# Six w_ada items on TensorE with silu(c) stationary in four column groups, and sums of squares between the products

## The chip, the cores and the metric

The kernel runs on one core of a Trainium2 chip. The metric is the device time of one execution in microseconds (us); the time before is the median of three runs.

## The reference, cut to what matters

Two layers of a decoder trunk work on x (256 tokens, 1024 channels, float32) and one condition vector c of 1024. Each layer does:

```
mod = silu(c) @ w_ada[l] + b_ada[l]          # w_ada[l] is 1024 x 6144
shift1, scale1, gate1, shift2, scale2, gate2 = split(mod, 6)
h  = rms_norm(x, g_norm1) * (1 + scale1) + shift1
...                                           # input projection, convolution and
merged = ...                                  # sparse attention, gated and merged
x  = x + gate1 * (merged @ w_out)
h2 = rms_norm(x, g_norm2) * (1 + scale2) + shift2
x  = x + gate2 * mixture_of_experts(h2)       # 32 experts, two per token
```

## The kernel before

Activations are kept with channels on the partitions: xT and hT are 128 x 8 chunks x 256 tokens. SyncE's queue loads all weights in one written order. The mixer's weights come as items of 2 MB (1024 x 512) into a ring of six regions; an item is loaded once the item six places before it has been used. Behind them come 32 experts of 3 MB in five slots that overlap the ring. The first expert's slot waits for the merged branches, the next four for the last ring items that lie under their slots, and from the sixth on each waits until the expert five places before it has been used.

A third of w_ada's columns for one sub-layer (2048 of 6144) is four items, `("ada", layer, third, quarter)`. The order of layer 0 (`mixer_items`) is: the four items of its own third 0; KVI, early 0, Q, early 1, early 2, CA, early 3 (early is third 1); CB, G0 to G3; late 0 (third 2), the two branch output matrices, late 1 to 3, the two halves of w_out; then the four items of layer 1's third 0, called next here. Layer 1 has no third 0 of its own to load.

An item can be used in two ways. VectorE (`ada_item`, L1200 to L1204) multiplies its eight row chunks of 128 x 512 by the column of silu(c) and adds them into a partial tile; TensorE then sums the partial's partitions with a column of ones (`sum_modulation`), in products of one column. TensorE can also use an item alone (`whole_ada_item`): the weights are stationary, 64 columns at a time, and one column of silu(c) moves. Before, two items, quarters 1 and 3 of layer 0's third 0, are used that way, and all others by VectorE. VectorE adds b_ada (`keep_modulation`, L1211) and makes the gain (L1214).

The norm: ScalarE squares xT in four pairs of chunks into hT (L972), TensorE sums each over the partitions with a matrix of ones (`sum_squares`, L596), ScalarE takes the root (L975), VectorE the reciprocal (L1219) and the product (L1221), and ScalarE (L980) and VectorE (L1233) apply gain and shift to four chunks each. After it, in the mixer, come the projection blocks (`run_block`, L530 and L536), in the order KVI, Q, CA and so on. VectorE in the meantime uses the early items and rotates the indexer's and the heads' q and k (L1259 to L1290), which TensorE transposes (L480) behind the CA block. At the mixer's end eight output products (L717) go into PSUM, with `sum_modulation` of the late third behind the fourth; VectorE adds them to xT (L1445) once it is through its items, and the second norm and the router (L471) follow. `keep_warm` (L477) issues products whose result nobody reads.

At the layer's end the experts' outputs are put back in token order by eight products (L892), VectorE adds them to xT (L1647), and the next layer's first norm begins.

A matrix product in float32 is two pairs of weight load and matmul in the profile.

Of the kernel before, what the change touches and what calls it, by code (L numbers as in the profile page):

```python
# [140 lines left out]
PE_ADA = [("ada", 0, 0, 1), ("ada", 0, 0, 3)]  # L141
# [18 lines left out]
def trunk_kernel(nc, w, constants, out):  # L160
    with ExitStack() as ctx:
# [21 lines left out]
        silu_c = sb("silu_c", [P, DC])  # L183
# [69 lines left out]
        made = ex("made").rearrange("p (c s) -> p c s", c=DC)  # L253

# [88 lines left out]
        x_turned, vec_turned, vec_kept, silu_c_ready = sem("x_turned"), sem("vec_turned"), sem("vec_kept"), sem("silu_c_ready")  # L343
        dve_step = sem("dve_step")
# [13 lines left out]
        OWN = ("item_used", "ada_used", "pe_ada_used", "mod_summed", "x_ready", "block_kept", "xe_ready", "gate_up_kept",  # L358
# [106 lines left out]
        def _(pe):  # L465
# [31 lines left out]
            for l in range(DEPTH):  # L497
# [3 lines left out]

                n_ada = 4 - len(PE_ADA) if l == 0 else 0

# [36 lines left out]
                def sum_modulation(bank, partial, used, nth=range(4)):  # L540

                    for at, quarter in enumerate(nth):
                        pe.wait_ge(*s.ada_used.at(used - len(nth) + 1 + at))
# [4 lines left out]
                    last.then_inc(s.mod_summed.sem, 1)  # L548

                def whole_ada_item(bank, which):  # L550

                    i = mixer_items(l).index(which)
                    pe.wait_ge(silu_c_ready, 1)
# [37 lines left out]
                def sum_squares(n):  # L591

                    for c in range(DC):
                        if c % 2 == 0:
                            pe.wait_ge(*s.sq_ready.at(4 * (n - 1) + c // 2 + 1))
                        last = mm(ps[:, 7, 0:T], ones, square[:, c, :], start=c == 0, stop=c == DC - 1)  # L596
                    last.then_inc(s.ssq_ready.sem, 1)

                sum_squares(1)
# [30 lines left out]
                sum_modulation(6, partial_early, n_ada + 4)  # L630
# [78 lines left out]
                for n in range(DC):  # L709
                    if n == 4:  # L710
                        sum_modulation(4, partial_late, n_ada + 8)
# [174 lines left out]
                for c in range(DC):  # L886
# [8 lines left out]
                    if c % 2:  # L895
                        last.then_inc(s.final_done.sem, 1)

# [10 lines left out]
        def _(pool):  # L908

            for l in range(DEPTH):  # L910
# [21 lines left out]
        def _(act):  # L932
            activate = nc.scalar.activation
            act.wait_ge(vec_kept, 2)
            activate(silu_c[:, :], row(0, "c"), ACT.Silu).then_inc(silu_c_ready, 1)
# [5 lines left out]
            for l in range(DEPTH):  # L941
# [763 lines left out]
```

## Time and profile before

| | us |
|---|---|
| median of 3 runs | 1012.75 (1010.68 to 1013.62) |
| profiled execution, its own time | 1014.54 |
| its span, first to last instruction | 1012.7 |
| TensorE matmul busy in it | 919.1 |
| VectorE busy | 493.9 |
| ScalarE busy | 222.4 |

The profile is of one execution. Busy times say how long an engine had work, not what set the end: that is read from the chain of waits and from the timeline of each stage. The mean granted TensorE clock over the span is 0.967 of full speed.

### The profile page before, as it was taken

How to read it: one execution, taken by the hardware profiler on the slowest of the kernel's cores; microseconds unless marked ns; L12 is line 12 of the kernel's file. 1: busy time of each engine (PE TensorE's matmuls, PEld its weight loads, DVE VectorE, ACT ScalarE, POOL GpSimd, SP SyncE). 2: the span in 40 equal slices, each digit the busy share in tenths (PEclk: the TensorE clock that was granted, in tenths of full speed). 3: DMA queues.
4: the chain of work that ended last, by engine and by line, in shares of the span. 5: the costliest groups of instructions: out<-in, count | busy, mean ns of one | idle time of the engine just before them, and what ended most of it. 6: DMA issues, size and time to landing. Idle time of an engine off the chain costs nothing.

```text
span 1012.7 us, 14812 instructions
## 1 busy us (share of the span) xinstructions
PE 919.1 (91%) x6072; PEld 637.1 (63%) x6072; DVE 493.9 (49%) x1081; ACT 222.4 (22%) x427; POOL 9.6 (1%) x20
## 2 busy tenths in 40 slices
PE   3799999999799999988889999999978999998886
PEld 3658788878755555444484787887876555544445
DVE  2578699799641111111148779989264111111113
ACT  2102232300312222211241213221032222221123
POOL 1000100000000000000000001000000000000000
PEclk9599999999799999999999998999989999999999
DMA  9999532479859999999994954343865999999971
GB/s 273 387 386 386 215 95 84 174 261 407 363 208 392 417 415 416 416 415 416 404 348 155 342 173 137 115 166 104 354 250 205 378 415 417 415 416 417 415 286 42
DMA packets 85832, 305.91 MB, mean 302 GB/s; under 512 B 4240, under 2 KB 6912, under 8 KB 69376
## 3 DMA queue, kind: packets, MB, share of 16 engines
q1 hardware_dynamic: 85344, 304.44, 77.1%
q0 software_dynamic: 416, 0.46, 0.6%
q8 instruction: 51, 0.84, 0.3%
q14 instruction: 21, 0.17, 0.0%
HBM read 303.84 MB, written 1.05 MB: 301 GB/s over the span
## 4 chain that ended last, share of the span: by engine, by line
PE 63%; SPq 12%; DVE 11%; DMA 9%; ACT 3%; issue 2%; DVEq 0%; ACTq 0%
PE ps L536 17%; PE ps L786 15%; PE ps L801 7%; DMA space<-in_w_up 7%; PE ps L530 5%; PE ps L480 5%; DVE space L1202 4%; SPq L449 4%; SPq L451 4%; PE ps L691 3%; SPq L455 3%; PE ps L717 3%; DMA space<-in_w_ada 2%; PE ps L471 2%; PE ps L766 2%
## 5 line engine op out<-in xcount | busy, mean ns | idle before, releaser
L786 PE MATMUL ps<-space,hT 128*64 128x256 f32 x2048 | 238.4, 386 | 28.0 <-DMA space<-in_w_up 24.0
L786 PEld LDWEIGHTS ps<-space,hT 128*64 128x64 f32 x2048 | 144.2, 138 | 106.5 <-DMA space<-in_w_up 29.4
L536 PE MATMUL ps<-hT,space 128*128 128x256 f32 x768 | 170.9, 384 | 0.0
L536 PEld LDWEIGHTS ps<-hT,space 128*128 128x128 f32 x768 | 146.8, 192 | 23.7 <-issue 3.6
L1575 DVE COPY space<-ps 128x256 f32<-128x256 f32 x64 | 27.2, 424 | 209.4 <-PE ps L786 209.4
L480 PEld LDWEIGHTS ps<-const,space 128*128 128x128 f32 (+1 forms) x564 | 64.6, 149 | 99.7 <-issue 86.2
L801 PE MATMUL ps<-space,rstd 128*64 128x512 f32 x512 | 124.0, 605 | 0.0
L480 PE MATMUL ps<-const,space 128*128 128x128 f32 (+1 forms) x564 | 98.4, 299 | 21.7 <-DMA space<-in_conv_w 11.6
L1069 ACT COPY space<-ps 128x512 f32 x64 | 37.7, 589 | 297.3 <-PE ps L480 297.3
L1202 DVE SCALAR_TENSOR_TENSOR space<-space,silu_c 128x512 f32<-128x512 f32 x132 | 99.2, 752 | 4.7
L1346 DVE SCALAR_TENSOR_TENSOR space<-space,taps 128x256 f32<-128x256 f32 x232 | 92.3, 478 | 0.0
L1581 DVE TENSOR_TENSOR rstd<-ps,std 128x128 f32<-128x128 f32 x64 | 18.7, 292 | 127.3 <-ACT std L1075 127.3
L717 PE MATMUL ps<-space 128*128 128x256 f32 x256 | 57.7, 382 | 3.4 <-DVE space L1428 3.4
L801 PEld LDWEIGHTS ps<-space,rstd 128*64 128x64 f32 x512 | 31.1, 136 | 47.2 <-issue 46.9
L717 PEld LDWEIGHTS ps<-space 128*128 128x128 f32 x256 | 48.0, 190 | 12.1 <-DVE space L1428 5.8
L530 PE MATMUL ps<-space,hT 128*128 128x512 f32 (+1 forms) x128 | 52.1, 569 | 2.9 <-ACT hT L980 2.9
L1078 ACT COPY space<-ps 128x512 f32<-128x512 f32 x64 | 37.5, 586 | 43.6 <-PE ps L801 43.6
L1572 DVE COPY hT<-space 128x512 f32 x64 | 27.3, 427 | 32.4 <-issue 19.6
L530 PEld LDWEIGHTS ps<-space,hT 128*128 128x128 f32 x128 | 24.8, 195 | 28.9 <-issue 28.4
L972 ACT ACTIVATE hT<-xT 128x512 f32<-128x512 f32 x16 | 9.8, 627 | 100.9 <-DVE xT L1445 94.8
L691 PE MATMUL ps<-space 128*128 128x256 f32 x128 | 28.8, 381 | 2.3 <-ACT space L1034 2.3
L701 PE MATMUL ps<-space 128*128 128x256 f32 x128 | 28.0, 379 | 0.0
(176 smaller groups left out, 760.3 us busy)
## 6 DMA issues: line engine op xcount, KB each, us to landing
space<-in_w_gate SPq DMA_DIRECT2D x64, 1024.0 KB, 18.6
space<-in_w_up SPq DMA_DIRECT2D x64, 1024.0 KB, 20.6
space<-in_w_down SPq DMA_DIRECT2D x64, 1024.0 KB, 18.5
space<-in_w_ada SPq DMA_DIRECT2D x24, 2048.0 KB, 15.2
space<-in_w_in SPq DMA_DIRECT2D x14, 2048.0 KB, 18.2
space<-in_w_out SPq DMA_DIRECT2D x4, 2048.0 KB, 7.9
space<-in_w_attn_out SPq DMA_DIRECT2D x2, 2048.0 KB, 8.5
space<-in_w_conv_out SPq DMA_DIRECT2D x2, 2048.0 KB, 9.0
```

The source lines that it names most:

```text
L449: sp.dma_start(gate_up_of(slot)[:, 0].rearrange("p c n -> p (c n)"), src("w_gate", "(p c) n -> p (c n)", c=DC)).then_inc(gate_up_in[l][slo ...
L451: sp.dma_start(gate_up_of(slot)[:, 1].rearrange("p c n -> p (c n)"), src("w_up", "(p c) n -> p (c n)", c=DC)).then_inc(gate_up_in[l][slot] ...
L480: return nc.tensor.transpose(dst, src, ident[0:n_rows, 0:n_rows])
L530: last = mm(ps[:, bank + t, 0:n], hT[:, c, t * P:(t + 1) * P], wt[:, c, :], start=c == 0, stop=c == DC - 1)
L536: last = mm(ps[:, bank + n // 2, (n % 2) * T:(n % 2 + 1) * T], wt[:, c, n * P:(n + 1) * P], hT[:, c, :], start=c == 0, stop=c == DC - 1)
L691: last = mm(ps[:, n // 2, (n % 2) * T:(n % 2 + 1) * T], wt[:, c, n * P:(n + 1) * P], attnT[:, c, :], start=c == 0, stop=c == 3)
L717: last = mm(ps[:, n // 2, (n % 2) * T:(n % 2 + 1) * T], wt[:, c, (n % 4) * P:(n % 4 + 1) * P], merged[:, c, :], start=c == 0, stop=c == DC ...
L786: last = mm(ps[g * BLK:(g + 1) * BLK, 0, 0:FE], xe[:, buffer, c, :], gate_up_of(slot)[:, g, c, :], start=c == 0, stop=c == DC - 1)
L801: last = mm(ps[half * BLK:(half + 1) * BLK, 2, :], hid[:, f, :], wt[:, f, half * 512:(half + 1) * 512], start=f == 0, stop=f == FC - 1)
L1069: return nc.scalar.copy(made[:, :, bass.ds(at, BLK)].rearrange("p (h c) s -> p h c s", h=2), ps[:, 3, :].rearrange("p (c h s) -> p h c s", ...
L1202: do(stt(out=acc, in0=wt[:, c, :], scalar=silu_c[:, c:c + 1], in1=acc, op0=ALU.mult, op1=ALU.add))
L1346: ins = stt(out=ca[:, c, :], in0=src, scalar=wt, in1=ca[:, c, :], op0=ALU.mult, op1=ALU.add)
```

## The change

Six items go to TensorE: all four of layer 0's third 0 and the last two of layer 1's third 0 (the last that layer 0 loads in its mixer). Their products are turned round. silu(c) is stationary, as a 128 x 32 tile per row chunk of which only the first column isn't zero, and the 512 columns of weights move. Chunk c goes to column group c % 4, so four groups of 32 output partitions of one PSUM bank each gather two chunks. ScalarE copies the bank to the partial tile (`keep_ada`), and `sum_modulation` sums it with ones as it does VectorE's partials. POOL zeroes the wide silu(c) first.

The sums of squares are split into four steps. The second norm's first three stand behind output products 3, 5 and 7, the first norm's of layer 1 behind final products 3, 5 and 7 of layer 0. VectorE updates the first pair of xT ahead of its last item, and the others after it. In layer 0 the ten warming products ahead of the second sum of squares go; the last step of the sum stands between the two items that TensorE uses.

```diff
-PE_ADA = [("ada", 0, 0, 1), ("ada", 0, 0, 3)]
+PE_ADA = [("ada", 0, 0, 0), ("ada", 0, 0, 1), ("ada", 0, 0, 2), ("ada", 0, 0, 3), ("ada", 1, 0, 2), ("ada", 1, 0, 3)]
+ADA_BANKS = (0, 1, 0, 1, 4, 6)
...
-        silu_c = sb("silu_c", [P, DC])
+        silu_c = sb("silu_c", [P, DC, QUAD])
...
-                    for i in range(4):
-                        n = 4 * which[3] + i
-                        for c in range(DC):
-                            last = mm_halves(ps[:, bank, n:n + 1], wt[:, c, i * P:(i + 1) * P], silu_c[:, c:c + 1],
-                                             start=c == 0, stop=c == DC - 1)
+                    if nth in (2, 3):
+                        pe.wait_ge(*s.pe_ada_kept.at(nth - 1))
...
+                    for c in range(DC):
+                        k = c % 4
+                        last = mm(ps[QUAD * k:QUAD * (k + 1), bank, :], silu_c[:, c, :], wt[:, c, :],
+                                  start=c < 4, stop=c >= 4)
                     last.then_inc(s.pe_ada_used.sem, 1)
...
                 if l == 0:
-                    for which in PE_ADA:
-                        whole_ada_item(2, which)
-                    sum_modulation(2, partial_first, n_ada, [q for q in range(4) if ("ada", 0, 0, q) not in PE_ADA])
+                    for p in range(4):
+                        sum_squares(s, 1, p)
+                    for which in PE_ADA[:3]:
+                        whole_ada_item(which)
+                    sum_modulation(2, partial_first, 0, 0, (0, 1, 2))
+                    keep_warm(6)
+                    whole_ada_item(PE_ADA[3])
+                    sum_modulation(2, partial_first, 0, 0, (3,))
...
+                    if n in (3, 5, 7):
+                        sum_squares(s, 2, (n - 3) // 2)
-                keep_warm(10)
-                sum_squares(2)
                 if l + 1 < DEPTH:
-                    sum_modulation(5, partial_next, n_ada + 12)
+                    whole_ada_item(PE_ADA[4])
+                    sum_squares(s, 2, 3)
+                    whole_ada_item(PE_ADA[5])
+                    sum_modulation(5, partial_next, l + 1, 0)
                 else:
+                    keep_warm(10)
+                    sum_squares(s, 2, 3)
                     keep_warm(8)
...
+                    if l + 1 < DEPTH and c in (3, 5, 7):
+                        sum_squares(sig[l + 1], 1, (c - 3) // 2)
+                if l + 1 < DEPTH:
+                    sum_squares(sig[l + 1], 1, 3)
...
+                def keep_ada(nth):
+
+                    act.wait_ge(*s.pe_ada_used.at(nth % len(PE_ADA) + 1))
+                    nc.scalar.copy(partial_of(PE_ADA[nth]), ps[:, ADA_BANKS[nth], :]).then_inc(s.pe_ada_kept.sem, 1)
...
+                    if l == 0 and n == 2:
+                        keep_ada(4)
                     act.wait_ge(*s.ssq_ready.at(n))
                     activate(std[:, :], ps[:, 7, 0:T], ACT.Sqrt, bias=eps, scale=1.0 / D).then_inc(s.std_ready.sem, 1)
+                    if l == 0:
+                        for nth in range(4) if n == 1 else (5,):
+                            keep_ada(nth)
...
                 if l + 1 < DEPTH:
                     ada_item(partial_next)
+                    update_x(0)
                     ada_item(partial_next)
+                else:
+                    update_x(0)
                 keep_modulation(l, 2, 4, summed + 2)
                 gains(1, SCALE2, "g_norm2").then_inc(s.gain_ready.sem, 1)
+                update_x(1)
...
+                    update_x(2)
...
+                update_x(3)
```

## Rows read from the trace of the kernel before

**Rows 1.** The page, chain that ended last, share of the span by engine.

```profile
PE 63%; SPq 12%; DVE 11%; DMA 9%; ACT 3%; issue 2%; DVEq 0%; ACTq 0%
```

**Rows 2.** The same chain in order of time: start us, us, what.

```profile
36.33 8.72 PE ps L471 x160
...
273.32 5.57 PE ps L766 x32
280.85 5.38 PE ps L786 x32
...
757.22 4.08 PE ps L766 x32
...
779.34 3.60 PE ps L786 x32
```

**Rows 3.** Timeline, layer 0's start: start us, us, engine, instruction, idle before.

```profile
26.33 5.13 PE L471 MATMUL ps<-silu_c,space 128*64 128x1 f32 x128
...
36.33 7.00 PE L471 MATMUL ps<-silu_c,space 128*64 128x1 f32 x128 [4.87 <-DMA space<-in_w_ada]
...
45.07 0.17 DVE L1211 TENSOR_TENSOR mod<-ps,vec 128x16 f32<-128x16 f32 x1 [7.87 <-PE ps L471]
...
46.22 26.78 PE L530 MATMUL ps<-space,hT 128*128 128x424 f32 x64 [1.19 <-ACT hT L980]
...
58.66 0.49 DVE L1200 TENSOR_SCALAR space<-space,silu_c 128x512 f32<-128x512 f32 x1 [4.81 <-DMA space<-in_w_ada]
...
74.16 1.36 DVE L1280 TENSOR_TENSOR space<-space 128x1152 f32<-128x1152 f32 x1 [0.96 <-ACT space L956]
```

**Rows 4.** Windows: length, busy by engine, clock, DMA share, GB/s.

```profile
59.50:73.00 13.50, 13.50 (x33) 6.04 (x32) 12.97 (x22) 0.84 (x2) 0.00 (x0) 1.00 1.04 386
...
258.00:262.00 4.00, 4.00 (x66) 3.93 (x67) 2.58 (x8) 1.26 (x3) 0.00 (x0) 0.50 1.04 423
```

**Rows 5.** Timeline, layer 0, from the rotation of q to the indexer.

```profile
84.69 0.23 DVE L1290 COPY space<-space 128x128 f32<-128x128 f32 x1
...
86.66 1.47 PE L480 MATMUL ps<-const,space 128*128 128x128 f32 x12
...
104.55 1.15 PE L574 MATMUL ps<-space 32*128 32x256 f32 x16
```

**Rows 6.** Timeline, the end of layer 0's mixer and its experts' first request.

```profile
230.42 2.03 PE L471 MATMUL ps<-const,space 128*64 128x1 f32 x64
230.68 0.48 DVE L1200 TENSOR_SCALAR space<-space,silu_c 128x512 f32<-128x512 f32 x1
...
232.38 14.08 PE L717 MATMUL ps<-space 128*128 128x256 f32 x64
...
248.69 3.22 DVE L1445 SCALAR_TENSOR_TENSOR xT<-ps,mod,xT 128x256 f32<-128x256 f32 x8
...
250.28 3.72 PE L596 MATMUL ps<-hT,const 128*128 128x256 f32 x16 [1.59 <-ACT hT L972]
...
257.18 2.08 ACT L980 ACTIVATE hT<-hT,mod,gain 128x256 f32<-128x256 f32 x4 [2.67 <-DVE hT L1221]
...
257.93 3.74 PE L471 MATMUL ps<-w_route,hT 128*64 128x36 f32 x64 [1.97 <-ACT hT L980]
...
286.24 0.33 SPq L449 DMA_DIRECT2D space<-in_w_gate  x1
```

**Rows 7.** The page's costliest groups: busy us, mean ns, idle before.

```profile
L801 PE MATMUL ps<-space,rstd 128*64 128x512 f32 x512 | 124.0, 605 | 0.0
...
L1069 ACT COPY space<-ps 128x512 f32 x64 | 37.7, 589 | 297.3 <-PE ps L480 297.3
```

**Rows 8.** Timeline, the end of layer 1's mixer.

```profile
733.38 2.40 PE L477 MATMUL ps<-const 128*128 128x128 f32 x20
...
735.61 3.62 PE L596 MATMUL ps<-hT,const 128*128 128x256 f32 x16
```

**Rows 9.** Timeline, end of layer 0: the next layer's sum of squares.

```profile
524.36 3.62 PE L596 MATMUL ps<-hT,const 128*128 128x256 f32 x16
```

More of the change, by code:

```diff
@@ L253, in trunk_kernel, with partial_of @@
         made = ex("made").rearrange("p (c s) -> p c s", c=DC)
+        def partial_of(item):
+            return (partial_first if item[1] == 0 else partial_next)[:, item[3], :]
         partial_first = mix("gates")[:, DC * T:].rearrange("p (i n) -> p i n", i=4)
@@ L538, in run_block, with sum_modulation @@
                     last.then_inc(s.item_used.sem, 1)
-                def sum_modulation(bank, partial, used, nth=range(4)):
-                    for at, quarter in enumerate(nth):
-                        pe.wait_ge(*s.ada_used.at(used - len(nth) + 1 + at))
+                def sum_modulation(bank, partial, ml, third, quarters=range(4)):
+                    for quarter in quarters:
+                        which = ("ada", ml, third, quarter)
+                        who, nth = used_by(mixer_items(l))[mixer_items(l).index(which)]
+                        pe.wait_ge(*(s.pe_ada_kept if who == "PE alone" else s.ada_used).at(nth))
                         for i in range(4):
@@ L588, in attention_unit, with sum_squares @@
                     last.then_inc(s.att_done.sem, 1)
[L591 to L595, printed above, removed]
+                def sum_squares(of, n, p):
+                    pe.wait_ge(*of.sq_ready.at(4 * (n - 1) + p + 1))
+                    for c in (2 * p, 2 * p + 1):
                         last = mm(ps[:, 7, 0:T], ones, square[:, c, :], start=c == 0, stop=c == DC - 1)
-                    last.then_inc(s.ssq_ready.sem, 1)
-                sum_squares(1)
+                    if p == 3:
+                        last.then_inc(of.ssq_ready.sem, 1)
                 if l == 0:
-                    for which in PE_ADA:
-                        whole_ada_item(2, which)
-                    sum_modulation(2, partial_first, n_ada, [q for q in range(4) if ("ada", 0, 0, q) not in PE_ADA])
+                    for p in range(4):
[6 more added lines that the diff above has]
+                    sum_modulation(2, partial_first, 0, 0, (3,))
                 else:
@@ L908, in _ @@
         def _(pool):
+            pool.memset(silu_c[:, :, :], 0.0).then_inc(silu_zero, 1)
             for l in range(DEPTH):
@@ L934, in _ @@
             act.wait_ge(vec_kept, 2)
-            activate(silu_c[:, :], row(0, "c"), ACT.Silu).then_inc(silu_c_ready, 1)
+            act.wait_ge(silu_zero, 1)
+            activate(silu_c[:, :, 0], row(0, "c"), ACT.Silu).then_inc(silu_c_ready, 1)
             for p in range(4):
@@ L1199, in ada_item @@
                     acc = partial[:, mixer_items(l)[i][3], :]
-                    do(ts(acc, wt[:, 0, :], silu_c[:, 0:1], None, ALU.mult))
+                    do(ts(acc, wt[:, 0, :], silu_c[:, 0, 0:1], None, ALU.mult))
                     for c in range(1, DC - 1):
-                        do(stt(out=acc, in0=wt[:, c, :], scalar=silu_c[:, c:c + 1], in1=acc,
+                        do(stt(out=acc, in0=wt[:, c, :], scalar=silu_c[:, c, 0:1], in1=acc,
                                op0=ALU.mult, op1=ALU.add))
-                    stt(out=acc, in0=wt[:, DC - 1, :], scalar=silu_c[:, DC - 1:DC], in1=acc,
+                    stt(out=acc, in0=wt[:, DC - 1, :], scalar=silu_c[:, DC - 1, 0:1], in1=acc,
                         op0=ALU.mult, op1=ALU.add).then_inc(s.ada_used.sem, 1)
@@ L1243, in _ @@
                 if l == 0:
-                    ada_item(partial_first)
                     summed = 1
@@ L1429, in _, with update_x @@
                        gates[:, 1, 2 * p:2 * p + 2, :], ALU.add).then_inc(s.merged_ready.sem, 1)
+                def update_x(p):
+                    if p % 2 == 0:
+                        dve.wait_ge(*s.out_done.at(p // 2 + 1))
+                    else:
+                        dve.wait_ge(*s.item_used.at(N_OUT + 1 + p // 2))
+                    for c in (2 * p, 2 * p + 1):
+                        ins = stt(out=xT[:, c, :], in0=ps[:, c // 2, (c % 2) * T:(c % 2 + 1) * T],
+                                  scalar=modulation(l, GATE1)[:, c:c + 1], in1=xT[:, c, :], op0=ALU.mult, op1=ALU.add)
+                    ins.then_inc(s.x_ready.sem, 1)
                 ada_item(partial_late)
@@ L1432, in _ @@
                     ada_item(partial_next)
+                    update_x(0)
                     ada_item(partial_next)
+                else:
+                    update_x(0)
                 keep_modulation(l, 2, 4, summed + 2)
                 gains(1, SCALE2, "g_norm2").then_inc(s.gain_ready.sem, 1)
+                update_x(1)
                 if l + 1 < DEPTH:
-                    ada_item(partial_next)
-                    ada_item(partial_next)
-                for c in range(DC):
-                    if c % 4 == 1 or c % 4 == 0:
-                        dve.wait_ge(*s.out_done.at(c // 4 + 1))
-                    else:
-                        dve.wait_ge(*s.item_used.at(N_OUT + 1 + c // 4))
-                    ins = stt(out=xT[:, c, :], in0=ps[:, c // 2, (c % 2) * T:(c % 2 + 1) * T],
-                              scalar=modulation(l, GATE1)[:, c:c + 1], in1=xT[:, c, :], op0=ALU.mult, op1=ALU.add)
-                    if c % 2:
-                        ins.then_inc(s.x_ready.sem, 1)
+                    update_x(2)
+                else:
+                    update_x(2)
+                update_x(3)
                 dve.wait_ge(*s.x_ready.at(8))
```

17 lines of the change are left out of this document (10 added, 7 removed).

## The prediction, made before the change was run

> **What bounds the kernel now.** I began with the page's chain of what ended last [rows 1]: TensorE holds 63% of it, the weight queue 12%, VectorE 11%. A stage that TensorE doesn't hold can give something only if what holds it is changed. Then I read the same chain in order of time at the places that the edit touches [rows 2], and the timeline around each of them.
>
> Layer 0's start: the 64 column products of one w_ada item are 128 instructions. The second such item begins only when its weights land, at 36.33 us, and takes 7.00; 32 instructions that add the partials follow, the modulation is read at 45.07, and the input projection starts at 46.22 [rows 3]. So here the end is set by the landing of the fourth item, and by 8.7 us of TensorE behind it. The DMA engines carry 386 GB/s in this stage, which is all they ever do here [rows 4]: landings don't come earlier.
>
> Behind it, VectorE is the second line. It waits for its second "early" item until 58.66, and has 0.96 us of idle before it starts q's RMS at 74.16 [rows 3]. It ends rotating q at 84.92; TensorE begins to transpose it at 86.66 [rows 5].
>
> Layer 0's end: VectorE's chain. It starts another item at 230.68, two more after it, and updates xT at 248.69; ScalarE squares it and TensorE's first sum of squares starts at 250.28, which is 1.59 us behind the update. The sum takes 3.72, and the router's products start at 257.93 [rows 6].
>
> The experts of layer 0: the sixth expert's weights are asked for at 286.24 [rows 6], when the first expert's weights have been used. From there to the end of the layer the queue is full, so a shift of the first expert moves everything behind it by the same amount, so long as the five experts ahead have landed.
>
> **The price of an item in the new form.** Eight products with silu(c) as 32 stationary columns and 512 moving columns, in four column groups. No row shows four column groups. The nearest is the experts' down product: 512 moving columns in two groups of 64, 512 instructions in 124.0 us, 0.242 each, so 0.97 per pair of products (two instructions each) [rows 7]. If four groups run together, an item is two rounds, 1.9 us; if only two do, four rounds, 3.8. Another near row is the indexer's: 16 instructions, 256 columns in four groups of 32 rows, in 1.15 us from first start to last end [rows 5]. Eight such products one at a time would take 3.7, since the sum of squares is eight of 256 columns in 3.72 [rows 6]. So four row groups do overlap, about threefold with the last one's tail counted. I take 1.9, and keep 3.8 as the upper bound. The lower bound, 1.7, is the same two rounds without that tail.
>
> This row can be set beside the Trainium skill, "TensorE: Matmul & The Clock Gate", Part 3 (Packing small matmuls): it gives a measured 3.07 times for four row tiles and 2.38 times for three column tiles. The trace agrees on the row tiles. By 3.07 on four column groups an item would be an estimated 2.2 to 2.4 us, and the sum below would come out about 0.7 worse.
>
> **Layer 0's start, step by step.** TensorE is through the sum of squares at 26.33. Items one and two are there and take 3.8, to 30.1; the third lands about 31 (5.4 us ahead of the fourth: 2.1 MB at 386 GB/s), done by 33; their sums, 48 instructions, take 1.5 (64 take 2.03 [rows 6]), six warming products 1.4 (20 instructions take 2.40 [rows 8]), to about 36. The fourth lands at 36.33: 1.9, a copy out of PSUM 0.6 [rows 7] with 0.1 of handover, 0.5 for 16 small sums, modulation at about 39.4 instead of 45.07. At half clock (before, the small instructions from 36.33 took 0.055 each, 7.00 for 128, against 0.032 at the end of the layer) 3.8 + 0.7 + 0.9 give 41.7. So 3.3 to 5.6 us earlier. The four items that VectorE and TensorE shared are now TensorE's alone; VectorE gains nothing by that, as it waited 7.9 us for the modulation anyway [rows 3].
>
> What is late next: the CA block's weights. From 58.66 two more items of 2.1 MB come ahead of its end, 10.8 us, so 69.5. Its product takes 14, to 83.5. VectorE's "early" items come when they land, so it is through the third at 73.2 as before, and only its 0.96 idle can go: q is rotated at 83.96 rather than 84.92. TensorE's transposes go from 86.66 to about 84.0. **Gain 2.6**, whichever clock the fourth item meets; later stages (indexer, attention, convolution) all follow TensorE's blocks, with VectorE idle 1 us or more at its waits for them. ScalarE's four copies of 0.6 lie in its 18 us of waiting.
>
> **Layer 0's end.** VectorE is relieved of two items of 5.9 us (the 18.0 us from 230.68 to 248.69 are three). It updates the first quarter of xT at 230.68, does the last item of the layer, then the rest. But the sums of squares now stand between the products. TensorE ends its first four at 230.42 and must wait for the first square until 230.68 + 1.59 = 232.3. From there it has: two sums 0.9, modulation sums 2.0, two products 7.0, 0.9, two products 7.0 (14.08 for four [rows 6]), 0.9, an item 1.9, and the last 0.9: ends 253.9, where before ended 254.0. So what the VectorE items held is now held by TensorE. The last item's products end at 255.8; the 64 small sums 2.0, in which the copy of 0.6 lies, give 257.8 against 257.93. **Gain 0.1.** With 3.8 an item: sum of squares at 255.8, last item 259.6, copy and sums to 261.5, a loss of 3.5. The squares' standard deviation, the copy behind it and the shift on ScalarE fit in the 3.2 that it had between (254.0 to 257.18 [rows 6]).
>
> A rule against this: the Trainium skill, "TensorEngine Tiling (Array Packing)", PSUM Bottleneck, warns that tiling doesn't speed up the evacuation. Here the copy is 0.6 us and mostly lies beside sums, so the term stays.
>
> The queue: the third expert's weights now wait for the item at 253 instead of 242.9, the fourth's for 255.8 instead of 248.9. Three experts are 9.4 MB, 23 us, done by 279, 7 us before 286.24. Hidden; each further us up to 7 too. SP's other waits are for items used earlier or at the same time.
>
> **From layer 0 to layer 1.** Before, the squares were summed in one run of 3.62 directly behind the last products, starting 524.36 [rows 9]. Two of the four pairs now stand ahead of the last products' end, which moves from 524.4 to 526.2. The last pair needs the last products, an update and a square, 1.6 to 1.7: it starts at 527.9 and ends at 528.8, before 528.0. The third pair only fills that wait. **Loss 0.85.**
>
> **Layer 1's end.** The work of TensorE is the same and only ordered anew: ten warming products stand ahead of the last pair, 2.40 [rows 8], which covers its 1.6. **0.** VectorE had done its updates early there.
>
> POOL's memset and the wider silu(c) at the start lie ahead of the weights' landing: 0.
>
> **Sum**: -2.6 - 0.1 + 0.85 = -1.85 us. It is made against the profiled execution, 1014.5 us by its own time with a span of 1012.7; the runs' median is 1012.75, so I carry over the difference only: 1010.9.
>
> **Rivals.**
> A. Four groups run only two at a time. The items are 3.8 each: 26.33 + 3 x 3.8 + 1.5 + 1.4 = 40.6, then 3.8 + 0.7 + 0.5 = 45.6, 0.5 later than before, so the 2.6 is gone; at the end +3.5; with the 0.85, +4.9: 1017.6. The change loses from about 3 us an item, and more than 3 us from about 3.5. For it: two groups are all that the experts' rows show. Against: the four row groups. Chance 0.17.
> B. The clock. Behind the router of layer 0 TensorE is at half clock for stretches: from 258 to 262 the granted clock is 0.50 [rows 4], the first sort takes 5.57 against 4.08 in layer 1, the first expert's product 5.38 against 3.60 [rows 2]. Before it stood 64 one-column sums and an idle stretch; now the last item's wide products stand there. If the clock holds, 3.3 us more are gained: 1007.6. Against: the later idle stretches in the routing stay as they are. Chance 0.2.
> C. The start's gain doesn't reach the experts, because a landing or VectorE's rotation takes it all: +0.75, 1013.5. For it: only 0.96 us of idle stand in VectorE's line. Against: TensorE had 1.7 of slack over it. Chance 0.13.
> My forecast 0.45, its own range 1009 to 1013; 0.05 for what I don't see.
>
> **Numbers.** The three runs of before lie 2.9 us apart, so 0.3%, 3 us, is about what a measurement tells from no change. Faster by more: B and the lower edge of mine, 0.26. Slower: A and some of the unseen, 0.2. Within: 0.54. The range reaches from B (a little under, 1007) to a little short of A, where an item takes some 3.6: 1016.5.
>
> **What would show it.** An item's 16 instructions in about 1.9 us; input projection at 41 to 43; transposes of q near 84, with TensorE waiting for VectorE; TensorE idle about 1.8 us behind the first half of the output product of layer 0; its sum of squares ending 2.6 earlier than before, not more; layer 1's start losing 0.85 of the lead. The prediction is wrong if an item takes over 3 us, or if layer 0's first expert starts more than 4 us earlier.

## The result and the profile after

| | before | after |
|---|---|---|
| median, us | 1012.75 (1010.68 to 1017.44, 7 runs) | 1007.17 (996.37 to 1008.12, 7 runs) |
| span of the profiled execution | 1012.7 | 1005.5 |
| mean granted clock | 0.967 | 0.983 |
| TensorE busy | 919.1 | 912.9 |
| VectorE busy | 493.9 | 471.0 |

The ratio is 0.9923, with a 95% interval of 0.9897 to 0.9949. The kernel became 0.8% faster. The forecast was 1010.9, 1.85 us faster, within a range of 1007 to 1016.5; a chance of 0.26 stood on a gain of more than 3 us, 0.54 on no change clear of 3 us. The median lies just inside the lower edge, but a gain clear of the noise was measured and none was forecast, so it missed. The clock in the table is that of one execution each: the other six of after have 0.972 to 0.986, so its rise isn't a property of the change.

First the page of after, the shares of the chain that ended last, to be set beside [rows 1]: hardly anything moves. A change of 7 us in 1000 isn't found in shares.

```profile
PE 64%; DVE 12%; DMA 10%; SPq 8%; ACT 3%; issue 2%; DVEq 0%; ACTq 0%
```

So I followed how far after is ahead of before at events that both have. The timeline of after at layer 0's start, beside [rows 3] and [rows 5]:

```profile
36.40 1.92 PE L571 MATMUL ps<-space,silu_c 128*32 128x512 f32 x16 [1.85 <-issue]
...
39.70 0.17 DVE L1248 TENSOR_TENSOR mod<-ps,vec 128x16 f32<-128x16 f32 x1 [8.83 <-PE ps L478]
40.85 27.05 PE L536 MATMUL ps<-space,hT 128*128 128x424 f32 x64 [1.20 <-DMA space<-in_w_in]
57.70 0.49 DVE L1237 TENSOR_SCALAR space<-space,silu_c 128x512 f32<-128x512 f32 x1 [4.20 <-DMA space<-in_w_ada]
68.11 14.05 PE L542 MATMUL ps<-hT,space 128*128 128x256 f32 x64 [0.21 <-DMA space<-in_w_in]
...
82.69 0.23 DVE L1325 COPY space<-space 128x128 f32<-128x128 f32 x1
83.06 1.96 PE L487 MATMUL ps<-const,space 128*128 128x128 f32 x16 [0.90 <-DVE space L1325]
```

The last item takes 1.92 as forecast, and the input projection starts 5.4 earlier. But look at the "early" item at 57.70: VectorE begins it when it lands, and it lands 0.96 earlier than before, though its place in the queue is the same. The input projection's 5.4 belong to this one trace: the fourth item starts at 36.40 here, behind 1.85 us of idle, and at 34.01 in e2's trace of the same kernel. The view of the item's own line gives count, then shortest, median and longest duration in ns:

```profile
L571 PE MATMUL ps<-space,silu_c x64: 589/592/617, 25.9 to 37.7; 128*32 128x512 f32 x64
```

16 instructions of 592 ns are 9.5 us of work in 1.92 us. At 0.97 for a round of products that run together, as the prediction priced it, that is two rounds of four and not four rounds of two.

The same timeline at layer 0's end, beside [rows 6]:

```profile
228.22 1.13 PE L607 MATMUL ps<-hT,const 128*128 128x256 f32 x4 [1.77 <-ACT hT L1004]
229.28 3.21 PE L478 MATMUL ps<-const,space 128*64 128x1 f32 x64
232.41 9.22 PE L733 MATMUL ps<-space 128*128 128x256 f32 x32
...
242.33 7.07 PE L733 MATMUL ps<-space 128*128 128x256 f32 x32
...
250.19 1.92 PE L571 MATMUL ps<-space,silu_c 128*32 128x512 f32 x16
...
253.22 0.47 ACT L1009 ACTIVATE std<-ps,const 128x256 f32<-128x256 f32 x1 [0.45 <-PE ps L607]
257.11 2.94 PE L478 MATMUL ps<-w_route,hT 128*64 128x36 f32 x64
...
274.17 0.77 PE L787 MATMUL ps<-sorter,hn_rounded 128*128 128x256 f32 x2 [6.25 <-issue]
```

TensorE waits 1.77 us for the first square. Behind that wait the 64 small sums take 3.21 rather than 2.03, and 32 instructions of the output product 9.22 rather than the 7.07 that the next 32 take. The windows show why (columns as in [rows 4]): the granted clock is 0.72 and then 0.54 of full speed, so a good part of both stretches runs at the lower of its two levels, 1.2 GHz.

```profile
228.00:232.00 4.00, 3.78 (x62) 3.40 (x64) 3.82 (x6) 0.16 (x1) 0.00 (x0) 0.72 1.05 410
232.00:237.00 5.00, 5.00 (x22) 4.12 (x21) 2.41 (x6) 0.63 (x1) 0.00 (x0) 0.54 1.03 429
258.00:262.00 4.00, 3.88 (x64) 3.47 (x64) 3.11 (x16) 1.77 (x4) 0.00 (x0) 1.00 1.01 416
```

Collected, us by which after is ahead of before: input projection 5.4, q's transposes 3.6, standard deviation of layer 0's second norm 0.8 (254.03 against 253.22), first sort -0.85, last expert weights of layer 0 landed 3.4, layer 1's first norm 2.2, its second norm 3.2, last expert weights of layer 1 landed 6.4, end 7.2. "Lead" is used for this number from here on. Part of the -0.85 is an accident of this trace: VectorE had the tile for the first sort ready at 270.80, 1.6 earlier than before (272.42), but TensorE began only 3.4 after that, at the end of 6.25 us of idle for which the profile names no cause (`issue`); in before and in e2 it began 0.9 after VectorE was ready. So at the first expert the edit shows no gain, and then 3 to 4 us are gained twice, over two stretches of experts whose code nobody touched. In the chain those stretches wait for the weight queue; in after the products that use the last weights start at

```profile
494.02 3.67 PE ps L807 x32
...
972.94 3.67 PE ps L807 x32
```

against 497.41 and 979.37 in the chain of before. One window over experts in the full stream, 310 to 400 us, first before, then after:

```profile
310.00:400.00 90.00, 90.00 (x647) 46.42 (x646) 16.01 (x42) 18.97 (x42) 0.00 (x0) 1.00 1.02 416
```

```profile
310.00:400.00 90.00, 90.00 (x646) 46.38 (x644) 16.00 (x42) 18.97 (x42) 0.00 (x0) 1.00 1.02 424
```

The busy times agree within 0.04 us and the clock is full in both; the last column differs: 416 and 424 GB/s. 27 experts of 3.146 MB are 85 MB, which is 204.2 us at 416 and 200.3 at 424: 3.9 us a layer, about what the landings gain. TensorE's busy share says nothing of it.

### The profile page after: what moved, and what is told of

It reads as the page before. It is cut to its first block, busy times and chain, and to the rows that moved or that the text cites. A ratio compares the mean times of both kernels' runs of the same rounds, so it can differ in the third digit from the quotient of the medians.

```text
span 1005.5 us, 14521 instructions
## 1 busy us (share of the span) xinstructions
PE 912.9 (91%) x5936; PEld 621.5 (62%) x5936; DVE 471.0 (47%) x1049; ACT 225.9 (22%) x433; POOL 9.9 (1%) x21
## 4 chain that ended last, share of the span: by engine, by line
PE 64%; DVE 12%; DMA 10%; SPq 8%; ACT 3%; issue 2%; DVEq 0%; ACTq 0%
PE ps L542 16%; PE ps L807 15%; PE ps L822 8%; DMA space<-in_w_up 7%; PE ps L487 5%; PE ps L733 4%; DVE space L1239 4%; SPq L456 3%; PE ps L707 3%; SPq L458 3%; PE ps L536 3%; SPq L462 2%; DMA space<-in_w_ada 2%; PE ps L787 2%; PE ps L607 2%
## 5 line engine op out<-in xcount | busy, mean ns | idle before, releaser
L807 PE MATMUL ps<-space,hT 128*64 128x256 f32 x2048 | 235.0, 382 | 22.5 <-DMA space<-in_w_up 18.5
L1239 DVE SCALAR_TENSOR_TENSOR space<-space,silu_c 128x512 f32<-128x512 f32 x108 | 81.2, 752 | 3.8
L733 PE MATMUL ps<-space 128*128 128x256 f32 x256 | 60.1, 392 | 3.4 <-DVE space L1463 3.4
L536 PE MATMUL ps<-space,hT 128*128 128x512 f32 (+1 forms) x128 | 52.4, 571 | 2.9 <-ACT hT L1017 1.7
L536 PEld LDWEIGHTS ps<-space,hT 128*128 128x128 f32 x128 | 24.8, 195 | 29.1 <-issue 27.5
L707 PE MATMUL ps<-space 128*128 128x256 f32 x128 | 28.8, 381 | 2.3 <-ACT space L1071 2.3
L991 ACT ACTIVATE space<-ps 128x1024 f32<-128x1024 f32 x8 | 8.2, 1024 | 88.4 <-PE ps L542 88.4
```

Of the source, the lines that this page charges most:

```text
L536: last = mm(ps[:, bank + t, 0:n], hT[:, c, t * P:(t + 1) * P], wt[:, c, :], start=c == 0, stop=c == DC - 1)
L707: last = mm(ps[:, n // 2, (n % 2) * T:(n % 2 + 1) * T], wt[:, c, n * P:(n + 1) * P], attnT[:, c, :], start=c == 0, stop=c == 3)
L733: last = mm(ps[:, n // 2, (n % 2) * T:(n % 2 + 1) * T], wt[:, c, (n % 4) * P:(n % 4 + 1) * P], merged[:, c, :], start=c == 0, stop=c == DC ...
L807: last = mm(ps[g * BLK:(g + 1) * BLK, 0, 0:FE], xe[:, buffer, c, :], gate_up_of(slot)[:, g, c, :], start=c == 0, stop=c == DC - 1)
L1239: do(stt(out=acc, in0=wt[:, c, :], scalar=silu_c[:, c, 0:1], in1=acc, op0=ALU.mult, op1=ALU.add))
```

## Experiments

Three things could have moved the rate: the chip and the hour (drift), the edited instructions, or the place of the data. The diff touches no DMA, but it does touch what is allocated: silu(c) grows from 8 to 256 floats per partition, so every tensor behind it, the weight ring too, moves up by 248 floats, 992 bytes. The ring's first byte goes from 47392 (32 past a multiple of 256) to 48384 (a multiple of 256). e1 to e4 ask whether the rate comes again and which edit goes with the time; e5 to e8, and then e9 to e12, move the address and the edits apart.

e1 to e4 were measured together, and so were e5 to e8 and e9 to e12. "Before" ran beside each of the three groups; its medians were 1012.51, 1013.58 and 1012.32 us, so across groups the ratios are compared, not the medians. The rate is that of the window 310 to 400 us.

| run | what | ring at byte | median us (range, runs) | ratio, 95% | GB/s |
|---|---|---|---|---|---|
| e1 | before | 47392 | 1014.14 (1010.58 to 1019.24, 12) | 1.0010 [0.9991, 1.0030] | 416 |
| e2 | after | 48384 | 1007.60 (1000.92 to 1009.99, 9) | 0.9938 [0.9916, 0.9961] | 424 |
| e3 | only the start's four items | 48384 | 1002.38 (998.33 to 1008.44, 6) | 0.9892 [0.9857, 0.9926] | 424 |
| e4 | after, small sums first | 48384 | 998.15 (995.94 to 1000.23, 5) | 0.9848 [0.9821, 0.9874] | 424 |
| e5 | before, moved by 992 | 48384 | 1004.41 (1002.57 to 1007.27, 6) | 0.9911 [0.9889, 0.9933] | 424 |
| e6 | before, moved by 32 | 47424 | 1013.89 (1010.09 to 1017.23, 12) | 1.0005 [0.9988, 1.0021] | 417 |
| e7 | after, ring in the old place | 47392 | 1017.78 (1015.57 to 1021.38, 12) | 1.0046 [1.0028, 1.0063] | 416 |
| e8 | e4, next layer's first norm in one run | 48384 | 1000.71 (997.80 to 1004.95, 6) | 0.9873 [0.9847, 0.9899] | 424 |
| e9 | e3, ring in the old place | 47392 | 1014.46 (1009.66 to 1017.82, 12) | 1.0006 [0.9985, 1.0027] | 415 |
| e10 | e4, ring in the old place | 47392 | 1013.43 (1006.19 to 1016.59, 12) | 0.9991 [0.9967, 1.0014] | 416 |
| e11 | before, moved by 96 | 47488 | 1012.97 (1009.95 to 1017.29, 10) | 1.0007 [0.9987, 1.0026] | 415 |
| e12 | before, moved by 224 | 47616 | 1003.54 (1002.64 to 1004.33, 4) | 0.9903 [0.9872, 0.9935] | 424 |

**e1 and e2: before and after once more.** Nothing is edited.

> The kernel before, unchanged, for a second trace and for the spread of a comparison of equals. The two first traces differ most in the rate of the weight stream once it never pauses: 416 GB/s before, 424 after, and the lead of 7.2 us grows by 3.6 us in each layer's experts where nothing was edited. Theory 1, the rate belongs to the execution or the chip: this trace and that of the kernel after, taken on the same chip, show one rate, and 416 need not come back. Theory 2, the change raises the rate: this shows 416 from 310 to 490 us and the kernel after 424. The ratio to before should be 1.000 within 0.003.

> The kernel after, unchanged, on the same chip as the first. Theory 1: the ratio shrinks to what stands in the edited stages: lead 4.0 us at the output product of layer 0, 0.8 at its standard deviation, 2 to 3 at the first sort where the instruction stream doesn't hold TensorE, less 1.2 at the layer's end: 1 to 3 us faster, ratio 0.997 to 0.999. Theory 2: the ratio stays at 0.992, and the experts' stages hold most of it.

Before is at 1.001 of itself, after at 0.994, again with 416 and 424 GB/s. So drift of the chip or the hour isn't the cause.

**e3: only the start.** The four items of layer 0's third 0 go to TensorE in the new form; the sums of squares and VectorE's order at the end stay as before.

```diff
-PE_ADA = [("ada", 0, 0, 1), ("ada", 0, 0, 3)]
+PE_ADA = [("ada", 0, 0, 0), ("ada", 0, 0, 1), ("ada", 0, 0, 2), ("ada", 0, 0, 3)]
...
-        silu_c = sb("silu_c", [P, DC])
+        silu_c = sb("silu_c", [P, DC, QUAD])
```

> Only the four items of layer 0's start go to TensorE; the last two stay with VectorE and the sums of squares stand in one run each, as before. If the start carries the gain: lead of 3.6 to 4.0 us at the output product of layer 0, and all of it still there at the first sort and at the start of layer 1, so faster than the whole change in its own structure, 4 us against before (ratio 0.996). If the end of layer 0 carries it (theory B of the prediction, the clock behind the router): under 4 us, and the whole change is faster than this one.

1002.38: less code of the change and more gain than the whole of it. This kernel has the wide silu(c) too, so it can't tell the start from the address; e9 does that.

**e4: the small sums first.** To test that the idle 1.77 us and the clock behind it cost the end of layer 0, the sums that were ready anyway are put into the wait.

```diff
                 for n in range(DC):
-                    if n == 4:
-                        sum_modulation(4, partial_late, l, 2)
                     if n % 4 == 0:
                         wt = item(DC)
...
                         last.then_inc(s.out_done.sem, 1)
+                    if n == 3:
+                        sum_modulation(4, partial_late, l, 2)
                     if n in (3, 5, 7):
```

> The kernel after, with the 64 small sums of the late third placed ahead of the first step of the sum of squares, so that TensorE has work while the first square is made. In the trace of after TensorE idles 1.77 us there, then runs sums and products at half clock (3.21 for 64 sums against 2.03, 9.22 for two products against 7.07). If the idle and the clock are the loss: the standard deviation of layer 0 comes 1.8 us (idle alone) to 5 us (idle and clock) earlier than in the kernel after, and the time falls by 2 to 5 us against it. If a rival holds, that VectorE's last item or the first square decides: no more than 0.5 us.

The timeline of e4:

```profile
226.08 2.03 PE L478 MATMUL ps<-const,space 128*64 128x1 f32 x64
228.04 1.13 PE L607 MATMUL ps<-hT,const 128*128 128x256 f32 x4
229.01 7.07 PE L731 MATMUL ps<-space 128*128 128x256 f32 x32
...
251.56 3.23 PE L478 MATMUL ps<-w_route,hT 128*64 128x36 f32 x64
```

The idle time ahead of the sum of squares is gone, the sums take 2.03 again and the products 7.07, and the router starts 5.6 us earlier than in after (257.11) and 6.45 earlier than in e2 (258.01). 2 to 5 us were expected, and the median is 9.4 us under e2's. The two traces say where most of it is: the first sort is 7.2 earlier (266.21 against 273.38), and the first expert's products 8.3 (273.74 against 282.05), as the sort too takes 5.6 rather than 6.7 us.

**e5: before, with memory moved by 992 bytes.** No instruction differs from before.

```diff
         silu_c = sb("silu_c", [P, DC])
+        sb("unused", [P, 248])
```

> The kernel before with 248 unused floats per partition behind silu(c), so that the weight ring and all that lies behind it stand at the addresses that they have in the kernel after: the ring at byte 48384 of the partition instead of 47392, which is 32 past a multiple of 64 and of 256. Not one instruction is added or moved. Theory of the address: the weight stream goes from 416 to 424 GB/s in the experts and from 387 to 408 in the mixer's items, and the time falls by 6 to 8 us (two stages of experts at 3.6 us each and some of layer 0's start). Rival, the stream's rate follows from the edited instructions or from their number: 416 and 387, ratio 1.000.

1004.41, 9.2 us under before, where 6 to 8 were expected: a tensor that nobody uses is worth at least as much as the whole change (the intervals of e2 and e5 overlap). The windows of e5, over the experts and at the mixer's start, where the queue is full too:

```profile
310.00:400.00 90.00, 90.00 (x648) 46.41 (x646) 16.01 (x42) 18.98 (x42) 0.00 (x0) 1.00 1.02 424
...
35.00:55.00 20.00, 18.71 (x181) 13.87 (x182) 7.87 (x15) 2.07 (x4) 0.00 (x0) 0.61 1.05 406
```

And the second of them in before, 387 GB/s against 406:

```profile
35.00:55.00 20.00, 17.48 (x181) 13.36 (x182) 9.60 (x17) 2.07 (x4) 0.00 (x0) 0.65 1.04 387
```

So the "386 GB/s", "which is all they ever do here", was what they do at that address.

**e6, e11 and e12: which address.** As e5, with 8, 24 and 56 unused floats: the ring then starts 64 bytes past a multiple of 256, 128 past one, and at a multiple of 512.

```diff
         silu_c = sb("silu_c", [P, DC])
+        sb("unused", [P, 8])
```

(8 is e6; e11 has 24 and e12 has 56 in that place.)

> The same with 8 unused floats: the ring moves by 32 bytes, to 47424, a multiple of 64 but not of 256. If 64 bytes are what the writes want: 424 and 408 GB/s as with the 992 bytes, the same time. If it is 256 bytes: 416 and 387, no gain. If only some of the packets gain: between.

> The kernel before with 24 unused floats: the ring at 47488, a multiple of 128 but not of 256. If a multiple of 128 is enough: 424 GB/s in the experts and 1004 to 1005 us. If it takes 256, as the run at 47424 (a multiple of 64, no gain) leaves open: 416 GB/s and 1013.

> The kernel before with 56 unused floats: the ring at 47616, a multiple of 256 and of 512. If a multiple of 256 is what matters: the same as with 992 bytes (there the ring is at 48384, a multiple of 256 and not of 512), 424 GB/s and 1004 to 1005 us. If the gain at 48384 came from another object's address that moved with it: 416 GB/s and 1013.

The window over the experts in e6, in e11 and in e12:

```profile
310.00:400.00 90.00, 90.00 (x646) 46.38 (x644) 16.02 (x42) 18.99 (x43) 0.00 (x0) 1.00 1.02 417
```

```profile
310.00:400.00 90.00, 90.00 (x648) 46.41 (x646) 16.03 (x42) 18.98 (x42) 0.00 (x0) 1.00 1.02 415
```

```profile
310.00:400.00 90.00, 90.00 (x648) 46.38 (x644) 16.01 (x42) 18.98 (x42) 0.00 (x0) 1.00 1.02 424
```

Three bases that are no multiple of 256 give 415 to 417, the two that are give 424; 48384 is no multiple of 512, and 47616 gives the same, so 512 isn't needed. How far memory moved doesn't matter either: 224 bytes do what 992 do. All tensors behind silu(c) moved together, and the ring and the experts' slots are where the stream goes; that it is them and no other tensor wasn't tried apart.

The base isn't all of it. Until some 35 us the stream ran at the low rate in after, at the same base at which e4 ran at the high one. The window 15 to 35 us, after and then e4:

```profile
15.00:35.00 20.00, 16.85 (x134) 10.73 (x132) 4.25 (x5) 7.49 (x13) 0.20 (x1) 1.00 1.05 387
```

```profile
15.00:35.00 20.00, 17.26 (x142) 11.11 (x144) 4.25 (x5) 7.50 (x13) 0.20 (x1) 1.00 1.05 407
```

e2, the very same kernel as after, has 408 in this window; e3 has 379. From 35 to 55 us all seven traces at a multiple of 256 carry 405 to 408, and the seven at other bases 386 to 388 in both windows. So a base off the multiple was never seen at the high rate, and one on it twice began at the low one; why is open. The "early" item lands at 58.2 to 58.9 us in the seven traces at other bases, and at 56.2 to 56.5 in five of those at a multiple of 256, at 57.70 in after and at 58.44 in e3.

The Trainium skill, "DMA: Bandwidth & Descriptors", section "How a descriptor splits into AXI transactions", says that a descriptor is cut into pieces of 256 bytes and that a read which doesn't start at such a boundary begins at the one below it. By that a row of 2048 bytes that starts 32 bytes off would touch 9 pieces and not 8, an estimated 12% more of them. The runs agree on the boundary of 256. They show less than the 12%, 2% of rate (416 to 424) and 5% (387 to 406), and here it is the address written that was moved, while the page's sentence is about a read; so that this splitting is the mechanism isn't shown.

**e7: after, with the ring in its old place.** The wide silu(c) is allocated last, and 8 unused floats stand where it was. The instructions are those of after.

```diff
-        silu_c = sb("silu_c", [P, DC, QUAD])
+        sb("unused", [P, DC])
...
         flag = sb("flag", [1, DEPTH], I32)
+        silu_c = sb("silu_c", [P, DC, QUAD])
```

> The kernel after with the wide silu(c) allocated last, and 8 unused floats in its old place, so that the ring stands where it stands in the kernel before (47392). Theory of the address: the weight stream is at 416 and 387 GB/s, and what is left is what the edited instructions do: the prediction's sum, -1.85, less 3.3 for the half clock behind the first square, so 0 to 2 us against before, ratio 0.998 to 1.001. Rival: 424 GB/s and a ratio of 0.993.

1017.78, a ratio of 1.0046 whose interval excludes 1: **at this address the edited instructions make the kernel slower**, by 0.5%. 0 to 2 us were expected, so that missed as well. This is the run on which the prediction's terms can be read, as it was worked out for this rate. Timeline of e7:

```profile
39.44 11.62 PE L537 MATMUL ps<-space,hT 128*128 128x424 f32 x32 [1.20 <-DMA space<-in_w_in]
...
58.66 0.49 DVE L1238 TENSOR_SCALAR space<-space,silu_c 128x512 f32<-128x512 f32 x1 [6.12 <-DMA space<-in_w_ada]
69.61 15.72 PE L543 MATMUL ps<-hT,space 128*128 128x256 f32 x64 [3.63 <-DMA space<-in_w_in]
83.65 0.23 DVE L1326 COPY space<-space 128x128 f32<-128x128 f32 x1
85.17 1.47 PE L488 MATMUL ps<-const,space 128*128 128x128 f32 x12
...
231.68 1.13 PE L608 MATMUL ps<-hT,const 128*128 128x256 f32 x4 [1.77 <-ACT hT L1005]
232.74 3.04 PE L479 MATMUL ps<-const,space 128*64 128x1 f32 x64
235.71 9.40 PE L734 MATMUL ps<-space 128*128 128x256 f32 x32
...
245.81 7.07 PE L734 MATMUL ps<-space 128*128 128x256 f32 x32
...
260.60 1.71 PE L479 MATMUL ps<-w_route,hT 128*64 128x36 f32 x26
```

The landings are back where before has them (58.66; the CA block's weights at 69.6, forecast 69.5). TensorE, now early, waits 3.63 us for those, the granted clock is 0.70 of full speed in the window from 68 to 72, and the product takes 15.72 instead of 14.0, so the transposes start at 85.17 rather than 84.0. At layer 0's end stands the same wait of 1.77, and behind it 3.04 and 9.40 where after has 3.21 and 9.22: together 3.3 us above 2.03 and 7.07. The router starts 2.7 later than before.

**e8: the boundary undone.** e4, with the next layer's first sum of squares in one run behind the last products.

```diff
-                    if l + 1 < DEPTH and c in (3, 5, 7):
-                        sum_squares(sig[l + 1], 1, (c - 3) // 2)
-                if l + 1 < DEPTH:
-                    sum_squares(sig[l + 1], 1, 3)
...
+                for p in range(4):
+                    sum_squares(s, 1, p)
                 if l == 0:
-                    for p in range(4):
-                        sum_squares(s, 1, p)
```

> The kernel after with two edits: the late third's small sums ahead of the first step of the sum of squares, and layer 1's first sum of squares in one run behind the last products of layer 0 again. The lead at that place fell by 1.2 us in after (3.4 to 2.2), and the prediction's sum has 0.85 for it. If so, this is 0.8 to 1.2 us faster than the kernel with the first edit alone (998.2). Rival: the warming products behind it hide the difference, 0.

Missed: 1000.71 against e4's 998.15, with ranges that overlap (997.80 to 1004.95, 995.94 to 1000.23). Within the traces the stretch is shorter as forecast: from the first of the last products (L913) to layer 1's input projection (L536) it is 19.8 us in e4 (504.01 to 523.82) and 18.65 in e8. The rows of e8:

```profile
505.57 0.36 PE L913 MATMUL ps<-spread,made_rounded 128*128 128x256 f32 x1
...
514.85 3.62 PE L607 MATMUL ps<-hT,const 128*128 128x256 f32 x16
...
524.22 25.36 PE L536 MATMUL ps<-space,hT 128*128 128x424 f32 x64 [1.74 <-ACT hT L1013]
```

The 1.16 saved stays to the end of the trace: e8 is 1.56 behind e4 ahead of the stretch, 0.40 behind it, and 0.39 at layer 1's second norm (729.65 against 729.26). What hides it is lost before, in code that is the same in both. e8 was 3.6 us ahead when the sixth expert's weights were asked for; here e4, then e8:

```profile
279.13 0.33 SPq L456 DMA_DIRECT2D space<-in_w_gate  x1
```

```profile
275.51 0.33 SPq L456 DMA_DIRECT2D space<-in_w_gate  x1
```

At the products with layer 0's last weights 0.6 of that is left (486.11 against 486.68), for a reason that the rows don't show; those products then take 5.36 rather than 3.67. So the boundary's order costs 1.2 in the traces; in the medians, which scatter by more, it isn't shown.

**e9: the start alone, at the old address.** As e3, with the allocation of e7.

> Only the four items of layer 0's start go to TensorE, and the ring stands where it stands in the kernel before (47392). This isolates the start's edit from the address. In the trace of the whole edit at this address the q transposes came 1.5 us earlier than before and the attention output 0.6. Theory of the start: 0.5 to 1.5 us faster than before, ratio 0.9985 to 0.9995, and so the whole loss of that kernel (4.2 us slower) is in the end of layer 0 and behind it. Rival: the loss is already in the start; then this is slower than before by 2 us or more.

1.0006 [0.9985, 1.0027]. The expected 0.5 to 1.5 us did not show; the interval leaves room for 1.5. The start is worth nothing that can be measured, at the rate for which 2.6 was forecast. Its trace is still ahead on the way (q's transposes at 84.13, 2.5 earlier; the second norm 2.0 earlier, at 252.06; the first sort 2.3 earlier, at 271.05). The sort then takes 6.6 us rather than before's 5.6, behind it the lead is 1.2 (the sixth expert's weights are asked for at 285.02 against 286.24), and the products with layer 0's last weights start at 497.49, where before has 497.41.

**e10: e4 at the old address.** As e4, with the allocation of e7.

> The whole edit at the address of before, with the late third's small sums ahead of the first step of the sum of squares. It isolates the stall behind the fourth output product from the address. If the stall (1.77 idle) and the half clock behind it (about 3.3) are what makes the edit lose: 5 us faster than the same kernel without this step (1017.8), so about 1012.5, equal to before or up to 2 us faster. At the other address the same step gave 9.4 us (1007.6 to 998.2), more than the 5 that the trace of after shows: rival, 9 us here too, 1008.5, and then something behind the standard deviation gains besides.

1013.43, level with before (0.9991). Against e7 that is 4.4 us by the medians and 5.6 by the ratios (1.0046 and 0.9991). In its trace:

```profile
229.44 2.03 PE L479 MATMUL ps<-const,space 128*64 128x1 f32 x64
231.41 1.13 PE L608 MATMUL ps<-hT,const 128*128 128x256 f32 x4
232.37 7.07 PE L732 MATMUL ps<-space 128*128 128x256 f32 x32
...
254.93 3.26 PE L479 MATMUL ps<-w_route,hT 128*64 128x36 f32 x64
```

So the loss at layer 0's end, the wait and the low clock behind it together, is real at either address: 4.4 to 5.6 us of the kernel at the old one, 9.4 at the new one (e4 against e2). At the first expert's products the traces are nearer to each other: 6.8 (277.46 against e7's 284.22) and 8.3. The rest of the difference is open.

## Why the prediction was wrong, point by point

**What failed first: "POOL's memset and the wider silu(c) at the start lie ahead of the weights' landing: 0".** The term was priced as instructions. Its price was in where it put everything else: -9 us (e5 and e12, ratios 0.9911 and 0.9903). With it fell the sentence that the DMA engines do 386 GB/s here at most and "landings don't come earlier": the one at 58.66 came 0.96 earlier in after and about 2.4 earlier in e2. Neither of the two signs that the prediction named for being wrong showed (an item takes 1.92, and the first expert's products start later, not 4 us earlier): it was wrong in a term that it had put at nothing without looking at addresses.

**What failed second: layer 0's end, "gain 0.1".** The 1.8 us of idle behind the fourth product was forecast and is there (1.77). That what follows runs at the lower clock was not: 3.04 + 9.40 against 2.03 + 7.07 is 3.3 us. I had used the same pattern the other way round in rival B, for the stretch behind the router, and didn't ask it of the idle time that the change itself makes. e4 and e10 take the wait away and the loss with it. They also put the small sums ahead of the wait, so what the wait alone would cost at this place wasn't tried.

**Layer 0's start, -2.6.** The steps hold: items 1.92, landing at 69.6, rotation through at 83.9 (forecast 83.96). "Whichever clock" held only in e9, where the transposes came at 84.13; in e7 they came at 85.17 for lack of clock. The size held in the middle of the layer and not at the end of it: e9's whole is 1.0006. Of its lead of 2.3 at the first sort 1.1 go in the sort, which runs longer, and the rest in the stream of experts. That is the step that failed here, "a shift of the first expert moves everything behind it by the same amount": from the sixth expert's request to the last weights e9 loses 1.3 us of lead against before and e8 loses 3.0 against e4, while e10's 3.4 arrive as 3.1 (282.84 against 286.24, 494.30 against 497.41) and e7's delay of 3.4 arrives unchanged (289.61 and 500.82). What eats a lead in the stream is open.

**The price of an item, 1.9.** Right, 1.92. Rival A falls. By the 3.07 that the Trainium skill, "TensorE: Matmul & The Clock Gate", Part 3, gives for four row tiles it would have been an estimated 2.2 to 2.4. The trace is under it.

**From layer 0 to layer 1, +0.85.** In after's trace the lead falls from 3.4 to 2.2 there, 1.2; e7 falls behind by a further 1.0 (3.4 at the last weights, 4.4 at the first norm, 532.44 against 528.01); e4 and e8 differ by 1.2 in the stretch. The mechanism is seen, and a little larger than forecast. In e7 it doesn't reach the end: at layer 1's output products (707.87 against 706.08) that trace is only 1.8 behind.

**Layer 1's end, 0.** The lead of after is 3.18 at the output products ahead of it (706.08 against 702.90) and 3.18 at the second norm's standard deviation (739.27 against 736.09), and e7 is 1.79 behind at both. Right.

**Rival B** gave 1007.6, and after is 1007.2, but not by its mechanism. The clock behind the router is full in after (1.00 from 258 to 262, and 64 router instructions in 2.94 rather than 3.74), and VectorE is ready for the sort 1.6 earlier, yet the first sort starts 0.85 later than before, behind the 6.25 us of idle, and takes 5.57 again. In the second profile of after, e2, the router takes 3.74 again, and the median is 1007.6. A time that matches is no evidence for the story beside it.

**The sum.** For the edit without the address the forecast was -1.85; e7's ratio, 1.0046, is +4.7 us on 1012.75. e7's trace is 0.6 ahead by 200 us, loses 3.3 at layer 0's end, and so is 2.7 behind at the router; it is 3.4 behind at the first expert's products, as its first sort takes 6.5 rather than 5.6, and 3.4 behind at the end. For the address nothing was forecast, and it was -9. The two together give after: 1012.75 + 4.7 - 9 = 1008.4, and 1007.2 and 1007.6 (e2) were measured. That 1007.17 lies inside the range of 1007 to 1016.5 is luck: two misses of opposite sign.

**The best version** is e4, 998.15 us, 0.9848 [0.9821, 0.9874] of before. At the old address the same code is at 0.9991: nearly all of the gain needs the address.

## What to carry to other kernels

When an edit changes the size of a tensor, compare the DMA rate of a full stream between the two traces before any instruction is explained, and put the base of what the stream fills at a multiple of 256 bytes. To price an edit's instructions, hold the addresses still; to price its side effect, move them alone. A reordering that leaves TensorE a short wait can be charged with the clock of what stands behind it, so fill the wait with small work that is ready. It need not be: e9 waited 1.84 us ahead of the CA block's product and still did it in 14.05, while e10 waited 2.33 and took 15.74. And check with two traces of one kernel before a difference of a microsecond between two kernels is explained.

## What the runs showed of the hardware

- The rate of a full weight stream changed with the base address in the partition of what it fills: 415 to 417 GB/s at 32, 64 and 128 bytes past a multiple of 256, 424 at two multiples of it; from 35 to 55 us 387 against 406. The kernel's time follows by 0.9%. In two of seven traces at a multiple of 256 the window from 15 to 35 us still ran at 379 and 387.
- Four column groups of 32 run together: 16 float32 instructions of 512 columns, 592 ns each, in 1.92 us.
- In after TensorE was idle for 1.77 us, and then did a step of the sum of squares (1.13) and 64 one-column products (3.21); over the next 5 us of dense products the granted clock was 0.54, between the levels of 2.4 and 1.2 GHz and mostly at the lower. In e4, with the sums ahead and no idle time, the same products took 7.07 us rather than 9.22.
